# Weight sums of two seven-product matmuls: from VectorE instructions to adding transfers within SBUF

### What does this kernel compute?

```python
# pool_mixer: 4096 features in, 2048 out
return (mixed * scale * jax.nn.silu(g)) @ w_out
...
# conv_ffn: 5504 features in, 2048 out
return (jax.nn.silu(g) * val) @ w_down
```

### Which lines change?

In pooling output and down the sums of weight blocks are made by GpSimd's adding transfers (`accum_op=ALU.add`), one raw slot onto another, each issued after the one before has landed and after VectorE has split the raw block that it overwrites. As a transfer only adds, all sums take plus signs, and the signs of the token sums and of the mixing of the results change with them. In those two stages the seven products of a quad are no longer in one run: the raw ones (B11, B22, B21) come first, and plain products are woven in ahead of and between the summed ones. The quad stage of the attention output keeps VectorE's additions, with the new signs. A quad's raw slots are given back later, some plain products move, and the mixing of the quads' results moves to after the last woven quad.

```diff
+RAW_BLOCKS, SUM_BLOCKS = ("B11", "B12", "B22", "B21"), ("T1", "T3", "T2", "T4")
+def woven(n, k, plains):
+    q = {part: [(part, n, k)] for part in RAW_BLOCKS + SUM_BLOCKS}
+    return (q["B11"] + q["B22"] + q["B21"] + plains[:2] + q["T1"] + q["T3"] + plains[2:3] + q["T2"] + plains[3:] + q["T4"])
...
-POOL_OUT = [P0[:9] + P1[:1] + PQ[0] + P1[1:4] + PQ[1] + P1[4:7] + PQ[2] + P1[7:] + P0[9:],
-            P2[:4] + PQ[0] + P2[4:7] + PQ[1] + P2[7:9] + P3[:1] + PQ[2] + P2[9:] + P3[1:]]
+POOL_OUT = [P0[:8] + P1[:1] + woven(0, 20, P1[1:4]) + woven(1, 24, P1[4:7]) + woven(2, 28, P1[7:]) + P0[8:],
+            P2[:4] + woven(0, 20, P2[4:7]) + woven(1, 24, P2[7:9] + P3[:1]) + woven(2, 28, P3[1:4]) + P2[9:] + P3[4:]]
...
-DOWN = [D0[:10] + DQ[0] + D1[:4] + DQ[1] + D1[4:8] + DQ[2] + D1[8:12] + DQ[3] + D1[12:] + D0[10:],
-        D2[:4] + DQ[0] + D2[4:8] + DQ[1] + D2[8:12] + DQ[2] + D3[:4] + DQ[3] + D2[12:] + D3[4:]]
+DOWN = [D0[:10] + woven(0, 24, D1[:4]) + woven(1, 28, D1[4:8]) + woven(2, 32, D1[8:12]) + woven(3, 36, D1[12:] + D0[10:11]) + D0[11:],
+        D2[:4] + woven(0, 24, D2[4:8]) + woven(1, 28, D2[8:12]) + woven(2, 32, D3[:4]) + woven(3, 36, D2[12:] + D3[4:5]) + D3[5:]]
...
-                released += [products + 3, products + 3, products + 5, products + 6]
+BY_DMA, BY_VECTOR = ("T2", "T3", "T4", "T4"), ("T3", "T3", "T2", "T4")
...
+            n = SUM_BLOCKS.index(kind)
+            if x.weight_sums:
+                t.add("w_summed")
+                act.wait_ge(S("w_summed"), 16 * t.n["w_summed"])
...
-            dve.tensor_tensor(b11, b12, b11, ALU.subtract).then_inc(S("w_sums"), 1)
-            dve.tensor_tensor(b12, b22, b12, ALU.subtract).then_inc(S("w_sums"), 1)
-            dve.tensor_tensor(b22, b22, b11, ALU.subtract).then_inc(S("w_sums"), 1)
-            dve.tensor_tensor(b21, b21, b22, ALU.subtract).then_inc(S("w_sums"), 1)
...
+        def weight_sums(x):
+            for q in x.weight_sums:
+                b11, b12, b22, b21 = (raw[:, (q["unit"] + n) % RAW, :] for n in range(4))
+                def arrived(n):
+                    u = q["unit"] + n
+                    pool.wait_ge(S(f"raw_full{u % RAW}"), 16 * (u // RAW + 1))
+                def split(part):
+                    pool.wait_ge(S("w_lo"), RAW + q[part] + 1)
+                def add_to(dst, src):
+                    if t.n["w_summed"]:
+                        pool.wait_ge(S("w_summed"), 16 * t.n["w_summed"])
+                    pool.dma_start(dst, src, accum_op=ALU.add).then_inc(S("w_summed"), 16)
+                    t.add("w_summed")
+                arrived(0)
+                arrived(1)
+                split("B11")
+                add_to(b11, b12)
+                arrived(2)
+                add_to(b12, b22)
+                split("B22")
+                add_to(b22, b11)
+                arrived(3)
+                split("B21")
+                add_to(b21, b22)
```

More of the change, by code:

```diff
@@ L82 @@
 DOWN_ENDING = DOWN_WHOLE[-RING:]
-DQ = [[("quad", n, k)] for n, k in enumerate(DOWN_QUADS)]
-DOWN = [D0[:10] + DQ[0] + D1[:4] + DQ[1] + D1[4:8] + DQ[2] + D1[8:12] + DQ[3] + D1[12:] + D0[10:],
-        D2[:4] + DQ[0] + D2[4:8] + DQ[1] + D2[8:12] + DQ[2] + D3[:4] + DQ[3] + D2[12:] + D3[4:]]
-DOWN_Y_STEPS = {6: 3, 7: 4, 11: 5, 13: 6, 17: 7, 22: 8}
+DOWN = [D0[:10] + woven(0, 24, D1[:4]) + woven(1, 28, D1[4:8]) + woven(2, 32, D1[8:12]) + woven(3, 36, D1[12:] + D0[10:11]) + D0[11:],
+        D2[:4] + woven(0, 24, D2[4:8]) + woven(1, 28, D2[8:12]) + woven(2, 32, D3[:4]) + woven(3, 36, D2[12:] + D3[4:5]) + D3[5:]]
+DOWN_Y_STEPS = {6: 3, 7: 4, 12: 5, 15: 6, 22: 7, 30: 8}
 DOWN_Y = [(0, 8), (8, 16), (16, 24), (24, 28), "sums", (28, 32), (32, 36), (36, 40), (40, 43)]
@@ L91, with paired_tables @@
 M2, M3 = ([("plain", c, (k, k + 1)) for k in range(0, 8, 2)] for c in (2, 3))
[L92 to L98, removed]
+MLA_OUT = [[], M2[:3] + in_one_run(0, 8) + M3[:2] + in_one_run(1, 12) + M2[3:] + M3[2:]]
+def paired_tables(first_unit, pairs, before, last_product):
+    loads, released, quads_end, plain_end, steps, quads = [], [], [], {}, [], []
@@ L99, in quad_tables @@
     last_quad = 0
     products = first_unit + before
-    for p, steps in enumerate(pairs):
-        for kind, c, kts in steps:
+    for p, pair in enumerate(pairs):
+        begun = {}
+        steps.append([])
+        for kind, c, kts in pair:
             if kind == "plain":
+                steps[-1].append((kind, c, kts, first_unit + len(loads)))
                 loads.append((kts, c))
                 released.append(products)
-                products += 1
-                plain_end[c] = products
-            else:
-                j1, j2 = (kts, kts + 1), (kts + 2, kts + 3)
-                loads += [(j1, 2 * p), (j1, 2 * p + 1), (j2, 2 * p + 1), (j2, 2 * p)]
-                released += [products + 3, products + 3, products + 5, products + 6]
-                products += 7
-                last_quad = products
+                plain_end[c] = products + 1
+            else:
+                if kind == "B11":
+                    begun[c] = len(quads)
+                    quads.append({"unit": first_unit + len(loads)})
+                    j1, j2 = (kts, kts + 1), (kts + 2, kts + 3)
+                    loads += [(j1, 2 * p), (j1, 2 * p + 1), (j2, 2 * p + 1), (j2, 2 * p)]
+                    released += [None] * 4
+                q = quads[begun[c]]
+                q[kind] = products
+                steps[-1].append((kind, c, kts, q["unit"]))
+                if kind == "T4":
+                    for n, part in enumerate(last_product):
+                        released[q["unit"] - first_unit + n] = q[part]
+                last_quad = products + 1
+            products += 1
@@ L114, in quad_tables @@
         quads_end.append(last_quad)
-    return loads, released, quads_end, plain_end
+    return loads, released, quads_end, plain_end, steps, quads
+BY_DMA, BY_VECTOR = ("T2", "T3", "T4", "T4"), ("T3", "T3", "T2", "T4")
 SINCE_POOL_OUT = 3 * 2 * len(POOL_QUADS)
-POOL_LOADS, POOL_RELEASED, POOL_QUADS_END, POOL_PLAIN_END = quad_tables(UNITS_END["pool"], POOL_OUT, 0)
+POOL_LOADS, POOL_RELEASED, POOL_QUADS_END, POOL_PLAIN_END, POOL_STEPS, POOL_SUMS = paired_tables(UNITS_END["pool"], POOL_OUT, 0, BY_DMA)
@@ L131 @@
 assert all(r <= UNITS_END["mla_out"] + SINCE_MLA_OUT - RAW + n for n, r in enumerate(MLA_OUT_RELEASED[-RAW:]))
-assert POOL_RELEASED[-RAW:] == [UNITS_END["pool_out"] + SINCE_POOL_OUT - RAW + n for n in range(RAW)]
+assert all(r <= UNITS_END["pool_out"] + SINCE_POOL_OUT - RAW + n for n, r in enumerate(POOL_RELEASED[-RAW:]))
 HEAD_CHUNKS = [("gate", 3), ("k", 0), ("v", 0), ("k", 1), ("gate", 4), ("v", 1), ("k", 2), ("gate", 5), ("v", 2),
@@ L451, in build, with __init__ @@
     class Paired:
-        def __init__(self, name, y, yh, yl, tiles, sums, sums_hi, sums_lo, quads, steps, loads, quads_end, plain_end, pairs_before):
+        def __init__(self, name, y, yh, yl, tiles, sums, sums_hi, sums_lo, quads, steps, loads, quads_end, plain_end, pairs_before, weight_sums):
             self.name, self.y, self.yh, self.yl, self.tiles = name, y, yh, yl, tiles
@@ L482, in build @@
     dsum = arena("down_sum", 120832, [128, 512])
[L483 to L486, removed]
+    pool_out = Paired("pool_out", y32, yh, yl, POOL_Y, psums, psums_hi, psums_lo, POOL_QUADS, POOL_STEPS, POOL_LOADS,
+                      POOL_QUADS_END, POOL_PLAIN_END, 0, POOL_SUMS)
+    down = Paired("down", fy, fyh, fyl, DOWN_Y, fsums, fsums_hi, fsums_lo, DOWN_QUADS, DOWN_STEPS, DOWN_LOADS,
+                  DOWN_QUADS_END, DOWN_PLAIN_END, 3, DOWN_SUMS)
     msums, msums_lo, msums_hi = (arena(f"mla_y_sums{n}", off, [128, 4, len(MLA_OUT_QUADS), 2, 128], dt)
                                  for n, off, dt in (("", 81920, F32), ("_lo", 81920, F32R), ("_hi", 90112, F32R)))
-    mla_out = Paired("mla_out", None, xh, xl, [], msums, [msums_hi[:, m] for m in range(4)], msums_lo, MLA_OUT_QUADS, MLA_OUT,
-                     MLA_OUT_LOADS, MLA_OUT_QUADS_END, MLA_OUT_PLAIN_END, 1)
+    mla_out = Paired("mla_out", None, xh, xl, [], msums, [msums_hi[:, m] for m in range(4)], msums_lo, MLA_OUT_QUADS, MLA_OUT_STEPS,
+                     MLA_OUT_LOADS, MLA_OUT_QUADS_END, MLA_OUT_PLAIN_END, 1, [])
     ps = ctx.enter_context(nc.psum_tensor("ps", [128, 8, 512], F32))[:]
@@ L989, in weight_slot, with plain @@
                     return w_hi[:, t.slot(ahead)], w_lo[:, t.slot(ahead)]
-                def plain(c, kts):
+                def plain(i, c, kts):
                     y_ready(kts[0])
@@ L1008, in block, with part @@
                         cols = slice(n * 512, n * 512 + 512)
-                        last = times(dst, yh_[:, n], yl_[:, n], wh[:, cols], wl[:, cols], n == 0 and begins(name), final and n == 1)
+                        last = times(dst, yh_[:, n], yl_[:, n], wh[:, cols], wl[:, cols], n == 0 and begins(bank), closing[bank] == i and n == 1)
                     last.then_inc(S("w_used"), 1)
                     t.add("more")
```

(200 more changed lines are left out.)

24 lines of the change are left out of this document (12 added, 12 removed).

### What does the profiler show before the change?

One profiled execution on the slowest core, in us unless ns is written; L12 is line 12 of the kernel. 1 busy time (PEld: TensorE's weight loads), 2 busy tenths in 40 slices (PEclk: granted clock), 3 DMA queues, 4 the chain that ended last, 5 costly groups with the idle time before them and its releaser, 6 DMA issues.

```text
span 2434.2 us, 33996 instructions
## 1 busy us (share of the span) xinstructions
PE 2423.9 (100%) x12679; PEld 2084.6 (86%) x12679; DVE 1720.3 (71%) x2083; ACT 1373.7 (56%) x1823; POOL 64.7 (3%) x79
## 2 busy tenths in 40 slices
PE   9999999999999999999999999999999999999998
PEld 8888888888889999888888888888988888888887
DVE  7675757899765656796756667665767657679887
ACT  6444444556656666565755556565644545455555
POOL 0000000001100000010000000000000000000001
PEclk9999999999999999999999999999999999999999
DMA  8666666565555554565585554454565565656654
GB/s 314 199 189 185 188 189 183 188 218 199 180 175 181 179 158 147 211 212 189 165 235 163 161 171 151 164 178 154 172 191 180 189 190 180 191 169 205 220 184 145
DMA packets 234595, 453.03 MB, mean 186 GB/s; under 512 B 14929, under 2 KB 60417, under 8 KB 233324
## 3 DMA queue, kind: packets, MB, share of 16 engines
q1 hardware_dynamic: 230960, 435.94, 55.9%
q0 software_dynamic: 3120, 14.90, 1.7%
q10 hardware_dynamic: 396, 0.59, 0.2%
HBM read 448.68 MB, written 2.69 MB: 185 GB/s over the span
## 4 chain that ended last, share of the span: by engine, by line
PE 99%; DVE 1%; ACT 0%; issue 0%; ACTq 0%; DVEq 0%
PE ps L813 25%; PE ps L815 13%; PE ps L779 12%; PE ps L781 12%; PE ps L780 12%; PE ps L963 6%; PE ps L964 6%; PE ps L965 6%; PE ps L737 1%; PE ps L844 1%; PE ps L846 1%; PE ps L845 1%; PE ps L1443 1%; PE ps L1214 0%; PE ps L1202 0%; PE ps L1401 0%
## 5 line engine op out<-in xcount | busy, mean ns | idle before, releaser
L2443 DVE TENSOR_TENSOR w_lo<-raw,w_hi 128x1024 fp32r<-128x1024 f32 x689 | 842.1, 1228 | 466.7 <-ACT w_hi L1613 446.8
L1613 ACT ACTIVATE w_hi<-raw 128x1024 fp32r<-128x1024 f32 x689 | 726.8, 1060 | 650.9 <-PE ps L815 357.7
L813 PE MATMUL ps<-x_hi_lo,w_hi 128*128 128x512 f32 x2336 | 821.0, 394 | 0.0
L815 PE MATMUL ps<-x_hi_lo,w_lo 128*128 128x256 f32 x2336 | 660.7, 283 | 0.0
L813 PEld LDWEIGHTS ps<-x_hi_lo,w_hi 128*128 128x128 f32 x2336 | 438.8, 188 | 101.2
L779 PE MATMUL ps<-w_hi,x_hi_lo 128*128 128x512 f32 (+3 forms) x1184 | 461.9, 390 | 0.0
L781 PE MATMUL ps<-w_hi,x_hi_lo 128*128 128x512 f32 (+3 forms) x1184 | 453.7, 383 | 0.0
L780 PE MATMUL ps<-w_lo,x_hi_lo 128*128 128x512 f32 (+3 forms) x1184 | 452.7, 382 | 0.0
L815 PEld LDWEIGHTS ps<-x_hi_lo,w_lo 128*128 128x128 f32 x2336 | 439.3, 188 | 0.0
L1790 ACT ACTIVATE w_hi<-raw 128x1024 fp32r<-128x1024 f32 (+1 forms) x201 | 209.4, 1051 | 169.8 <-PE ps L965 152.2
L2451 DVE TENSOR_TENSOR w_lo<-raw,w_hi 128x1024 fp32r<-128x1024 f32 (+1 forms) x201 | 243.2, 1228 | 35.4 <-ACT w_hi L1790 35.1
(11 more groups left out here) (469 smaller groups left out, 2711.9 us busy)
## 6 DMA issues: line engine op xcount, KB each, us to landing
raw<-in_w_up SPq DMA_DIRECT2D x160, 512.0 KB, 3.9
raw<-in_pool_w_in SPq DMA_DIRECT2D x126, 512.0 KB, 3.8
raw<-in_w_in SPq DMA_DIRECT2D x96, 480.0 KB, 3.8
raw<-in_w_down SPq DMA_DIRECT2D x84, 512.0 KB, 5.1
raw<-in_pool_w_out SPq DMA_DIRECT2D x64, 512.0 KB, 4.8
raw<-in_ple_w_gate SPq DMA_DIRECT2D x64, 512.0 KB, 4.3
raw<-in_mla_w_in SPq DMA_DIRECT2D x56, 448.0 KB, 3.5
raw<-in_pool_w_group SPq DMA_DIRECT2D x32, 512.0 KB, 4.1
```

The lines of the kernel that those rows point to most:

```text
L813: pe.matmul(bank, w_hi[:, slot, cols], xs[:, k].rearrange("p s n -> p (s n)"), start=k == 0, stop=False, skip_group_check=True)
L815: last = pe.matmul(bank[:, 0:T], w_lo[:, slot, cols], xs[:, k, 0, :], start=False, stop=k == nkt - 1, skip_group_check=True)
L1613: act.activation(w_hi[:, t.slot(), :], raw[:, slot, :], ACT.Copy).then_inc(S("w_hi"), 1)
L2443: dve.tensor_tensor(w_lo[:, t.slot(), :], raw[:, u % RAW, :], w_hi[:, t.slot(), :].bitcast(F32), ALU.subtract)\
```

### What were the times without the change?

| | |
|---|---|
| time, median of 3 runs | 2436.83 us (2435.7 to 2437.18) |
| span of the profiled execution | 2434.2 us |
| TensorE matmul busy | 2423.9 us (100%) |
| VectorE busy | 1720.3 us (71%) |
| ScalarE busy | 1373.7 us (56%) |
| GpSimd busy | 64.7 us (3%) |
| one addition of two raw blocks on VectorE | 1.22 us, 64 of them |
| granted TensorE clock, mean | 0.999 |

### Did it help?

Slower: a run takes 5.5% more time than it did.

The changed kernel took 2571.37 us (median of 4, 2569.32 to 2572.23) against 2436.6 us of the kernel before in the same job: 134.8 us more, a ratio of 1.055 (95% interval 1.0538 to 1.0568). The profiled execution's span is 2567.5 us, 133.3 us longer than before.

A forecast was written before the change was run, and what follows sets the result against it. TensorE was taken as the bound, with about 0 to gain; serial adds cost 24 us in pooling output and 8 us in down, so 2437 + 32 = 2469 us, range 2434 to 2535 us.

The forecast's parts named there:

- the 32 us: Pooling output and down: total predicted loss, 4.0 us for each of 6 quads plus 1.0 us for each of 8.
- TensorE had nothing to gain: Pooling output and down: TensorE is the bound and doesn't wait for VectorE, so removing 56 additions gains about 0.
- the four adds go out serially and set the quad's pace: Both stages: each add waits for the one before, 5.5 us each, 22 us a quad against 18.0 and 21.0 us.
- the adds of one quad follow straight on those of the one before: Both stages: the next quad's adds follow on the same queue, with nothing between; a quad lasts 22 us.
- the order itself is free: Both stages: the prediction gave the woven order no cost term; only the serial adds came in.
- The rival, adds that land in 4.5 us or less and hide: Both stages: adds hide behind raw and plain products, time stays at 2437 us; chance 0.37 for within 0.2%.

### Why was the prediction wrong: the chain was there, longer than reckoned, and the new order cost time by itself?

The forecast was 2469 us (2434 to 2535), slower; measured were 2571.37 us against 2436.6 us. The direction was right, the 32 us were 134.8 us, and the time lies above the range.

**The main cause is the serial chain of adding transfers.** A quad is four weight blocks multiplied in seven products, four of them with sums (T1 to T4) that four adds make. Each add waits until the one before has landed. With the same 56 transfers of 512 KB onto the same slots, but with standing data as their source so that a quad's adds don't wait for one another, the kernel took 2500.88 us: 70.5 us of the 134.8 us were gone, though each add then took over 11 us instead of 5 us to land. With the new order kept and the sums made by VectorE the kernel took 2483.68 us, so 47.1 us belong to the order. The 17.2 us between these two are what the adds cost without the chain: their load beside the weight loads, and the wait of each summed product for its own add. No run parts these; 20 adds that no product waited for cost about 11.3 us. 47 + 17 + 71 = 135 us.

**That TensorE had nothing to gain: right.** Before, it waited 2.7 us in the whole kernel. Taking the 56 additions off VectorE (busy 118 us in pooling output after, 145 us before) gave nothing.

**That the four adds go out serially and set the quad's pace: right as a mechanism, and mis-sized.** An add was put at 5.5 us from one issue to the next, four of them at 22 us. In the changed kernel's trace a quad's adds took 10.12, 4.50, 4.54 and 5.02 us, with half a microsecond ahead of each: 26 us. So three of the four took no longer than reckoned, 5.0 to 5.5 us from issue to issue, and the first took twice as long. It went out at 509.70 us, just as the slots of the quad before came free and five weight loads of 512 KB were issued (507.96 to 510.72 us): the DMA engines were busy 0.97 of that stretch, 0.61 to 0.64 in the next two.

**That the adds of one quad follow straight on those of the one before: wrong, and it was a term left out.** In pooling output the next quad's first add waits for the split of its B11, which stands behind the split of T4, which waits for the last add: 1.06 + 2.37 us of ScalarE and VectorE stand in the loop, which measured 29.9 us instead of 22 us. In down a weight load stands in it too, and the fourth add does not. In the chain of waits there (the changed kernel; start us, us, what):

```profile
2310.48 9.78 DMA raw<-raw
...
2320.79 5.59 DMA raw<-raw
...
2326.91 4.51 DMA raw<-raw
...
2332.54 1.24 DVE w_lo L2480
...
2333.79 4.79 DMA raw<-in_w_down
...
2339.70 1.24 DVE w_lo L2480
...
2341.56 9.46 DMA raw<-raw
```

After three adds T2 is split, which frees the slot of T1; the next quad's first block is loaded into that slot (4.79 us), split, and only then added to: 31.1 us a quad against 21.0 us of matmuls, where 22 us had been reckoned.

**That the order itself is free: wrong.** The sum had no term for it. The order alone cost 47.1 us. By that run's trace the next quad's loads wait until T2, the last sum but one, is split, and in pooling output such a loop of load, split, sums and products measured 22.0 us a quad against 18.0 us. That the late release of the slots is the cause is a reading of the trace; no run changed it alone. These 47 us are part of the 134.8 us, but with the adds on the path the loops merge, so the shares hold for this way of taking the parts off, one after the other.

**The rival, adds that land in 4.5 us or less and hide: half seen.** The adds that went out among few loads did take 4.5 us. It was the first add of each quad and the splits that filled the loop. Even had they hidden, the 47 us that the order cost with VectorE's sums would most likely have stood.

The Trainium skill's page "DMA: Bandwidth & Descriptors" (section "Anatomy of one DMA — SWDGE (gpsimd) path") gives about 2.0 us fixed plus the bytes over 436e3 per us for a GpSimd transfer, which would be an estimated 3.2 us for 512 KB. Measured were 4.50 us for 512 KB and 3.27 to 3.31 us for 256 KB: the second 256 KB cost 1.2 us, about 218e3 bytes per us, half the page's rate, and what remains, 3.3 - 1.2 = 2.1 us, agrees with its fixed part.

### What carries over to other kernels?

When work moves from an engine to transfers that depend on each other, add up the whole loop from one first transfer to the next (landings, issue gaps, and the splits and loads that stand between them), and hold it against the pace of the engine that bounds the kernel: here 30 us against 18. Relief for an engine that the bounding engine doesn't wait for was worth nothing here, while the order that was made for it cost 47.1 us by itself. Before blaming the transfers' bytes, run the same bytes with nobody waiting in series: here the landings doubled and the kernel still got 70.5 us faster.

### What was not expected of the hardware?

An adding transfer within SBUF took 1.2 us more for 512 KB than for 256 KB (4.5 against 3.3 us), half the rate of the formula above; no run here moved such bytes without adding. The Trainium skill's page "Collectives: The Full Stack" (section "The bandwidth ceiling: the fold count and why AG ≠ RS ≠ AR") says of ReduceScatter, a collective transfer that adds, that the add needs two source reads and so pushes twice the traffic of a copy; the factor of two agrees, though no run here shows the reads themselves.

TensorE's clock fell where TensorE waited. The granted clock was 1.00 in both stages before and 0.92 and 0.93 after, and 0.77 in the quad from 536 to 566 us; the busy time of the 512-column matmuls grew with it. The changed kernel's groups of instructions in pooling output (busy us, mean ns, idle before) show it:

```profile
L987 PE MATMUL ps<-w_hi,pool_y_hi 128*128 128x512 f32 x187 | 80.4, 430 | 25.1 <-DVE w_lo L2480 25.1
L988 PE MATMUL ps<-w_lo,pool_y_hi 128*128 128x512 f32 x187 | 78.3, 419 | 0.0
```

The mean was 396 and 395 ns in the same stage before. In the run with the order alone, nine matmuls behind a wait in pooling output followed one another at 0.43 us instead of 0.23 us, the lower of the two levels (1.2 GHz instead of 2.4 GHz), and stood in the chain of waits. With that order alone TensorE was busy 2440.7 us, 16.8 us longer than before for the same matmuls, and waited 29.9 us for splits: so up to 16.8 of the order's 47.1 us are slower matmuls. In the changed kernel TensorE was busy 46.8 us longer than before, but the loop of adds has no TensorE piece, so slower matmuls there fill time that would be waiting otherwise.
